# A depthwise convolution taken from GpSimd and shared between TensorE and VectorE

## The chip, the cores and the metric

The kernel runs on one core of a Trainium2 chip. Its engines are TensorE (PE; PEld is its weight load), VectorE (DVE), ScalarE (ACT), GpSimd (POOL) and the queues that issue transfers (SP's and POOL's). The metric is the device time of one execution in microseconds; a kernel is judged by the median of its runs.

## The reference

One inference step of a two-layer decoder trunk, for 256 prompt tokens and 8 samples of one token that share all weights. Layer 0 mixes tokens with a gated MLP over chunks, layer 1 with the convolution module that the change is about; each layer then has cross-attention over 256 memory tokens and a channel mixer (dense, then two of eight experts). Cut to layer 1's token mixer and what lies beside it:

```
def conformer_conv(h, buf, w_pw1, w_dw, b_dw, ln_g, ln_b, w_pw2):
    a, gate = jnp.split(h @ w_pw1, 2, axis=-1)
    c = a * jax.nn.sigmoid(gate)
    ext = jnp.concatenate([buf, c], axis=1)        # 30 earlier rows, then c
    y = causal_depthwise(ext, w_dw) + b_dw         # 31 taps per channel, 1024 channels
    y = jax.nn.silu(layernorm(y, ln_g, ln_b))
    return y @ w_pw2, ext[:, -30:]

def memory_kv(mem, g, w_k, w_v):                   # does not depend on h
    mn = rmsnorm(mem, g)
    return mn @ w_k, mn @ w_v
```

A depthwise convolution mixes no channels: output channel d at token t is the sum over 31 taps j of w_dw[j, d] times ext[t + j, d].

## The kernel before

Activations lie with channels on the 128 partitions, in eight channel tiles (index k, 0 to 7) of 264 columns: 256 prompt tokens and 8 samples. All weights are fp32. To multiply in fp32r, each weight piece (2048 columns a partition, 1 MB) is split in two: ScalarE copies `raw` to `whi` (L936) and VectorE makes `wlo = raw - whi` (L1286); a product is then three matmuls for each pair of tiles (L546 to L548, or L539 to L541 where the tokens are stationary). Three pieces are split ahead; `raw` has six buffers that SP's queue fills when `lo_done` frees them.

There is no scheduler. Each engine has its own program, written out in order, and every engine goes through the same list of pieces: `pieces(stage, count, post)` calls `post(n)` for piece n, which holds the stage's own work, and then `split(n + 3)`. What is written into `post` thus stands in front of the next split on that engine. ScalarE's split of piece n + 3 also waits for TensorE to finish piece n.

Layer 1's convolution goes through these stages. `pw1` (8 pieces) gives gate and value; VectorE writes their gated product c into `ce`, which has 30 columns of padding in front (GpSimd clears them, `pad_done`). `k1` and `v1` (4 pieces each) are the memory's keys and values; they don't need c, and the convolution's prompt part lies beside them. In `k1` VectorE copies each piece out of its banks into `kT`, in `v1` ScalarE copies it into `vm` (L1005). At the start of k1 `memory_lo` (L1373) makes the lower halves of the memory tokens, one per row tile, and TensorE's first piece waits for them one by one.

The taps are shared by channel tile. Tiles 4 to 7 are VectorE's: for each tap one fused multiply-add from `ce` into `cv` (L1622, the first tap of a tile L1619), `conv_part`, four taps of four tiles behind each of the eight pieces. Tiles 0 to 3 are ScalarE's and GpSimd's, two tiles at a time: ScalarE scales a shifted stretch of `ce` by the tap's weight into one of two buffers `tap` (L1126), GpSimd adds it to `cv` (L485). `tap_done` and `tap_added` hand the buffers over. `taps(first, last)` writes two such units behind each of the last five pieces of pw1 and the rest behind the pieces of k1 and v1 (`tap_share`). The samples' taps are VectorE's (`samples_conv`, between k1 and v1).

Then follow, on TensorE, the transposes of the keys (`k_tok`, L568), and the layer norm: `ln_a1` sums `cv` over the channels with eight fp32 matmuls against ones (L560), VectorE subtracts the mean (`layer_norm_a`, L1379 and on), `ln_b1` sums the squares, and the normed, activated tiles feed `pw2`. The small jobs of TensorE go through four banks in turn, numbered in the order of the table `AUX`: job n takes bank 4 + n mod 4 and waits until job n - 4 has been copied out (`aux_free`).

Of the kernel before, what the change touches and what calls it, by code (L numbers as in the profile page):

```python
# [5 lines left out]
F32 = mybir.dt.float32  # L6
# [37 lines left out]
CONV_POOL = 4  # L44
# [69 lines left out]
for _name, _count in (  # L114
    [("vec", 1), ("mem_t", 4), ("x_t", 8), ("ws_t", 2), ("ws_0", 1), ("rms_mix0", 1), ("k_tok0", 4), ("ln_a0", 1), ("ln_b0", 1),
     ("v_smp", 2), ("v_tok", 4), ("mixed", 4)] + [(n + "0", c) for n, c in _ATT]
    + [("rms_ffn0", 1), ("rms_mix1", 1), ("state_t", 4), ("k_tok1", 4), ("ln_a1", 1), ("ln_b1", 1), ("c_tok", 4)]
    + [(n + "1", c) for n, c in _ATT] + [("y_tok", 6), ("route", 1), ("pos", 2)]
):
    AUX[_name] = _n  # L120
    _n += _count
# [10 lines left out]
class Own:  # L132
# [10 lines left out]
    def settle(self, lag=0):  # L143

        if self.count - lag > self.waited:
            self.waited = self.count - lag
            self.eng.wait_ge(self.chain, self.waited)


def build_step(nc, ctx, a, out):  # L150
# [77 lines left out]
    tap = at("tap", [P, 2, 2, TP], F32, e_off + 41920)  # L228
# [58 lines left out]
    gate_done, af_done, glu_done, tap_done, tap_added = (sem(n) for n in ("gate_done", "af_done", "glu_done", "tap_done", "tap_added"))  # L287
# [124 lines left out]
    def _(pool):  # L412
# [62 lines left out]

        for u in range(CONV_POOL // 2 * TAPS):
            pair, j = u // TAPS, u % TAPS
            if j == 0:
                continue
            i = u - pair - 1  # L480
            pool.wait_ge(tap_done, u + 1)
            if i > 0:
                pool.wait_ge(tap_added, i)
            acc = cv[:, 2 * pair:2 * pair + 2, 0:TP]
            pool.tensor_tensor(acc, acc, tap[:, i % 2, :, :], ALU.add).then_inc(tap_added, 1)  # L485
# [24 lines left out]
    def _(pe):  # L510
# [7 lines left out]
        def product(stage, count, hi, lo, ready=None, tokens_stationary=False, start=0):  # L518

            for n in range(FIRST[stage] + start, FIRST[stage] + start + count):
# [28 lines left out]
                mm.then_inc(piece_done, 1)  # L551

# [47 lines left out]
        def memory(i, hi, lo):  # L600
            product(f"v{i}", 4, hi, lo, None, True)
# [128 lines left out]
        for j in range(4):  # L730
            y = aux("state_t", j)
            half, kq = j // 2, j % 2
            for kk in range(4):
                mm = turn(y[:, kk * 120:(kk + 1) * 120], st_in[:, half, (4 * kq + kk) * P:(4 * kq + kk + 1) * P], 4 * STATE)
            mm.then_inc(aux_ready, 1)
        product("k1", 4, xh[:, :, 0:MEM], xl[:, :, 0:MEM], (x_done, XW["mem1"]))
        memory(1, xh[:, :, 0:MEM], xl[:, :, 0:MEM])

        channel_sum("ln_a1", cv, {0: [(samples_done, 1), (tap_added, TAPS - 1)], 4: [(conv_done, 1)],
                                  2: [(tap_added, 2 * (TAPS - 1))]}, (0, 1, 4, 5, 6, 7, 2, 3))  # L740
# [182 lines left out]
    def _(act):  # L923
# [205 lines left out]
        def glu_post(n):  # L1129
            glu_gate(n)  # L1130
            o = n - FIRST["pw1"]
            if o >= 3:
                taps(EARLY * (o - 3), EARLY * (o - 2))

        EARLY = 2
        UNITS = CONV_POOL // 2 * TAPS - 5 * EARLY
# [15 lines left out]
        pieces("k1", 4, tap_share)  # L1152
# [3 lines left out]
        def values_post(n):  # L1156
            values_out(n)
            tap_share(n)
# [3 lines left out]
        act.wait_ge(tap_added, CONV_POOL // 2 * (TAPS - 1))  # L1162
# [112 lines left out]
    def _(dve):  # L1275
# [316 lines left out]
        normed_pieces("pw1", 8, "mix1", glu)  # L1592
# [17 lines left out]
        def conv_part(quarter):  # L1610

            if quarter == 0:
                dve.wait_ge(pad_done, 1)
                dve.wait_ge(glu_done, KT)
            for j in range(4 * quarter, min(4 * quarter + 4, TAPS)):
                for k in range(CONV_POOL, KT):
                    w = vecs[:, k, V_DW + j:V_DW + j + 1]
                    if j == 0:
                        own(dve.tensor_scalar(cv[:, k, 0:TP], ce[:, k, 0:TP], w, vecs[:, k, V_BDW:V_BDW + 1], ALU.mult, ALU.add))  # L1619
                    else:  # L1620
                        own.settle(3)
                        own(dve.scalar_tensor_tensor(out=cv[:, k, 0:TP], in0=ce[:, k, j:j + TP], scalar=w, in1=cv[:, k, 0:TP],  # L1622
# [260 lines left out]
```

## Time and profile before

| | us |
|---|---|
| median of 3 runs | 1945.55 (1941.26 to 1947.16) |
| the profiled execution | 1943.53 |
| its span | 1941.6 |
| busy: TensorE matmuls, VectorE, ScalarE, GpSimd | 1750.8, 1471.8, 1103.7, 125.6 |

TensorE is busy for 90% of the span. The busy share is a mean over stages with different limits; more than half of the span is the experts' work, and layer 1's convolution is a short stretch between 505 and 710 us. All times in the rows below are microseconds from the span's start unless marked ns. In rows in order of time, xN means that N instructions of a kind were merged; the time is then from the first start to the last end, and instructions of one engine overlap a little at their ends, so that the distance from start to start is shorter than a duration. In brackets stands the engine's idle time before the instruction and who ended it. A matmul of plain fp32 has two records, one of fp32r has one.

### The profile page before, as it was taken

The page shows a single profiled execution, that of the slowest core. Times are in us where ns is not written, and L with a number is a line of the kernel's source. Part 1 is how long each engine was busy: PE and PEld are TensorE (multiplying, and loading weights), DVE is VectorE, ACT ScalarE, POOL GpSimd, SP SyncE. Part 2 cuts the span into 40 slices and gives each one's busy share as a digit, 9 for nine tenths or more (in the row PEclk, how much of TensorE's full clock was granted, in tenths as well). Part 3 has the DMA queues.
Part 4 walks back from the last instruction along what each step waited for, and adds up shares of the span by engine and source line. Part 5 has one row for each costly group of instructions (what it writes and reads, how often), then busy time and mean ns, then how long its engine had stood idle before and what let it go on. Part 6 is the DMA issues. An engine that isn't in the chain of part 4 may idle for free.

```text
span 1941.6 us, 25412 instructions
## 1 busy us (share of the span) xinstructions
PE 1750.8 (90%) x9628; PEld 1486.5 (77%) x9628; DVE 1471.8 (76%) x1661; ACT 1103.7 (57%) x1071; POOL 125.6 (6%) x118
## 2 busy tenths in 40 slices
PE   5998989999984279879999999999999999999996
PEld 5998659999984277377878878878878788887884
DVE  5566746665579966656878878879888788887886
ACT  3543344443465534345766767757767577676674
POOL 0000100000066500100000000000000000000000
PEclk8999789999997689789999999999999999999998
DMA  8744725555631246535999989989989899899892
GB/s 257 230 156 167 279 99 162 176 176 183 212 122 62 94 149 215 210 98 198 371 325 338 355 295 359 373 286 369 329 310 374 311 340 376 291 373 352 304 372 106
DMA packets 282774, 492.77 MB, mean 254 GB/s; under 512 B 7712, under 2 KB 99872, under 8 KB 282634
## 3 DMA queue, kind: packets, MB, share of 16 engines
q1 hardware_dynamic: 271946, 449.59, 66.4%
q0 software_dynamic: 10704, 41.48, 5.8%
q8 instruction: 84, 1.38, 0.3%
q14 instruction: 40, 0.33, 0.1%
HBM read 485.57 MB, written 6.41 MB: 253 GB/s over the span
## 4 chain that ended last, share of the span: by engine, by line
PE 80%; DVE 12%; ACT 4%; issue 2%; DMA 2%; SPq 0%; DVEq 0%; ACTq 0%
PE bank L878 15%; PE bank L880 15%; PE bank L879 15%; PE bank L546 8%; PE bank L547 7%; PE bank L548 7%; DVE cv L1622 5%; PE bank L568 2%; PE bank L674 2%; PE bank L560 2%; DVE wlo L1286 2%; ACT whi L1209 1%; PE bank L809 1%; DVE wlo L1737 1%; PE bank L699 1%
## 5 line engine op out<-in xcount | busy, mean ns | idle before, releaser
L1737 DVE TENSOR_TENSOR wlo<-raw,whi 128x2048 fp32r<-128x2048 f32 x333 | 761.8, 2289 | 155.2 <-ACT whi L1209 154.3
L1209 ACT ACTIVATE whi<-raw 128x2048 fp32r<-128x2048 f32 x333 | 638.3, 1917 | 270.0 <-PE bank L880 270.0
L878 PE MATMUL bank<-whi,xeh 128*128 128x512 f32 x896 | 357.1, 399 | 7.9 <-issue 6.0
L880 PE MATMUL bank<-whi,xel 128*128 128x512 f32 x896 | 352.1, 393 | 0.0
L879 PE MATMUL bank<-wlo,xeh 128*128 128x512 f32 x896 | 349.1, 390 | 0.0
L546 PE MATMUL bank<-xh,whi 128*128 128x264 f32 (+1 forms) x1056 | 306.7, 290 | 22.1 <-DVE xl L1358 8.6
L1286 DVE TENSOR_TENSOR wlo<-raw,whi 128x2048 fp32r<-128x2048 f32 (+1 forms) x93 | 210.9, 2267 | 147.6 <-ACT whi L936 147.2
L547 PE MATMUL bank<-xl,whi 128*128 128x264 f32 (+1 forms) x1056 | 303.0, 287 | 0.0
L548 PE MATMUL bank<-xh,wlo 128*128 128x264 f32 (+1 forms) x1056 | 302.8, 287 | 0.0
L936 ACT ACTIVATE whi<-raw 128x2048 fp32r<-128x2048 f32 (+1 forms) x93 | 175.7, 1890 | 166.8 <-PE bank L548 153.7
L546 PEld LDWEIGHTS bank<-xh,whi 128*128 128x128 f32 x1056 | 202.8, 192 | 24.2 <-issue 16.9
L547 PEld LDWEIGHTS bank<-xl,whi 128*128 128x128 f32 x1056 | 203.2, 192 | 0.2
L548 PEld LDWEIGHTS bank<-xh,wlo 128*128 128x128 f32 x1056 | 202.1, 191 | 0.0
L878 PEld LDWEIGHTS bank<-whi,xeh 128*128 128x128 f32 x896 | 168.5, 188 | 43.6 <-issue 8.7
L878 PE MATMUL bank<-whi,hTh 128*128 128x512 f32 x448 | 179.3, 400 | 20.3 <-DVE hTl L1770 20.3
L880 PEld LDWEIGHTS bank<-whi,xel 128*128 128x128 f32 x896 | 168.3, 188 | 37.8
L879 PEld LDWEIGHTS bank<-wlo,xeh 128*128 128x128 f32 x896 | 168.4, 188 | 35.5
L880 PE MATMUL bank<-whi,hTl 128*128 128x512 f32 x448 | 178.6, 399 | 0.0
L879 PE MATMUL bank<-wlo,hTh 128*128 128x512 f32 x448 | 177.3, 396 | 0.0
L878 PEld LDWEIGHTS bank<-whi,hTh 128*128 128x128 f32 x448 | 86.0, 192 | 40.4 <-DVE wlo L1737 21.3
L879 PEld LDWEIGHTS bank<-wlo,hTh 128*128 128x128 f32 x448 | 86.0, 192 | 19.0
L880 PEld LDWEIGHTS bank<-whi,hTl 128*128 128x128 f32 x448 | 85.6, 191 | 19.3
(298 smaller groups left out, 2080.1 us busy)
## 6 DMA issues: line engine op xcount, KB each, us to landing
raw<-in_moe_w_gate SPq DMA_DIRECT2D x112, 1024.0 KB, 5.8
raw<-in_moe_w_up SPq DMA_DIRECT2D x112, 1024.0 KB, 5.9
raw<-in_moe_w_down SPq DMA_DIRECT2D x112, 1024.0 KB, 5.7
kv<-in_cache_mem_k POOLq DMA_DIRECT2D x16, 1024.0 KB, 6.0
raw<-in_b_w_pw SPq DMA_DIRECT2D x12, 1024.0 KB, 5.4
raw<-in_ffn_w_gate SPq DMA_DIRECT2D x11, 1024.0 KB, 5.3
raw<-in_ffn_w_up SPq DMA_DIRECT2D x11, 1024.0 KB, 5.3
raw<-in_w_xk SPq DMA_DIRECT2D x8, 1024.0 KB, 10.5
```

What stands on the lines that cost most here:

```text
L546: pe.matmul(y, w_hi[:, cols], x_hi, start=first, stop=False)
L547: pe.matmul(y, w_hi[:, cols], x_lo, start=False, stop=False)
L548: mm = pe.matmul(y, w_lo[:, cols], x_hi, start=False, stop=last)
L560: mm = pe.matmul(y[:, 0:T], ones[:, :], src[:, k, :], start=(k == order[0]), stop=(k == order[-1]))
L878: pe.matmul(y[:, :], x_hi, w_hi, start=first, stop=False)
L879: pe.matmul(y[:, :], x_hi, w_lo, start=False, stop=False)
L880: mm = pe.matmul(y[:, :], x_lo, w_hi, start=False, stop=last)
L936: act.activation(whi[:, n % SPLIT, 0:w], raw[:, n % RAW, 0:w], ACT.Copy).then_inc(hi_done, 1)
L1209: act.activation(whi[:, p % SPLIT, :], raw[:, p % RAW, :], ACT.Copy).then_inc(hi_done, 1)
L1286: dve.tensor_tensor(wlo[:, n % SPLIT, 0:w], raw[:, n % RAW, 0:w], whi[:, n % SPLIT, 0:w].bitcast(F32), ALU.subtract).then_inc(lo_done, 1)
L1622: own(dve.scalar_tensor_tensor(out=cv[:, k, 0:TP], in0=ce[:, k, j:j + TP], scalar=w, in1=cv[:, k, 0:TP], op0=ALU.mult, op1=ALU.add))
L1737: dve.tensor_tensor(wlo[:, p % SPLIT, :], raw[:, p % RAW, :], whi[:, p % SPLIT, :].bitcast(F32), ALU.subtract).then_inc(lo_done, 1)
```

## The change

GpSimd has no part in the convolution any more. Tiles 5, 6 and 7 go to TensorE (`PE_CONV`): for each tap ScalarE makes a 128 by 128 diagonal matrix of the tap's weights, by scaling the identity (`diags`, a ring of eight in `diag`), and TensorE multiplies it with the shifted stretch of `ce`, summing the 31 taps in one bank (`conv_share`); ScalarE then copies the bank to `cv` and adds the bias. These matmuls are plain fp32. The 93 units of tile and tap are spread over the eight pieces of k1 and v1, 11 or 12 behind each product. Tiles 0 to 4 are VectorE's, 155 taps, of which 20 stand behind the last five pieces of pw1 and the others behind the pieces of k1 and v1. Before a tap VectorE waits for the previous tap of the same tile (`own.until`). The sums of `ln_a1` take tiles 5, 6, 7 first. Three jobs `pconv` come into the table `AUX` before `k_tok1`, which renumbers the banks of later jobs.

```
-CONV_POOL = 4
+PE_CONV = (5, 6, 7)
+DIAGS = 8
+def conv_units():
+    out, at = [], {k: 0 for k in range(KT - len(PE_CONV))}
+    for j in range(TAPS):
+        for k in range(4):
+            out.append((k, j))
+        if j >= 3:
+            out.append((4, j - 3))
+    out += [(4, j) for j in range(TAPS - 3, TAPS)]
+    return out
+CONV = conv_units()
+EARLY = 4
+PE_UNITS = [(k, j) for k in PE_CONV for j in range(TAPS)]
+def pe_share(o):
+    return PE_UNITS[len(PE_UNITS) * o // 8:len(PE_UNITS) * (o + 1) // 8]
...
-    + [("rms_ffn0", 1), ("rms_mix1", 1), ("state_t", 4), ("k_tok1", 4), ("ln_a1", 1), ("ln_b1", 1), ("c_tok", 4)]
+    + [("rms_ffn0", 1), ("rms_mix1", 1), ("state_t", 4), ("pconv", len(PE_CONV)), ("k_tok1", 4), ("ln_a1", 1), ("ln_b1", 1), ("c_tok", 4)]
...
-    tap = at("tap", [P, 2, 2, TP], F32, e_off + 41920)
+    diag = at("diag", [P, DIAGS, P], F32, e_off + 41920)
...
-        for u in range(CONV_POOL // 2 * TAPS):
-            pair, j = u // TAPS, u % TAPS
-            if j == 0:
-                continue
-            i = u - pair - 1
-            pool.wait_ge(tap_done, u + 1)
-            if i > 0:
-                pool.wait_ge(tap_added, i)
-            acc = cv[:, 2 * pair:2 * pair + 2, 0:TP]
-            pool.tensor_tensor(acc, acc, tap[:, i % 2, :, :], ALU.add).then_inc(tap_added, 1)
...
                 mm.then_inc(piece_done, 1)
+                if post is not None:
+                    post(n)
...
+        def conv_share(n):
+            for k, j in pe_share(n - FIRST["k1"]):
+                u = PE_UNITS.index((k, j))
+                if j == 0:
+                    conv_bank[k] = aux("pconv", PE_CONV.index(k))
+                pe.wait_ge(diag_done, u + 1)
+                mm = pe.matmul(conv_bank[k][:, 0:TP], diag[:, u % DIAGS, :], ce[:, k, j:j + TP], start=(j == 0),
+                               stop=(j == TAPS - 1))
+                mm.then_inc(aux_ready if j == TAPS - 1 else diag_used, 1)
+        def memory(i, hi, lo, post=None):
+            product(f"v{i}", 4, hi, lo, None, True, post=post)
...
-        product("k1", 4, xh[:, :, 0:MEM], xl[:, :, 0:MEM], (x_done, XW["mem1"]))
-        memory(1, xh[:, :, 0:MEM], xl[:, :, 0:MEM])
-        channel_sum("ln_a1", cv, {0: [(samples_done, 1), (tap_added, TAPS - 1)], 4: [(conv_done, 1)],
-                                  2: [(tap_added, 2 * (TAPS - 1))]}, (0, 1, 4, 5, 6, 7, 2, 3))
+        product("k1", 4, xh[:, :, 0:MEM], xl[:, :, 0:MEM], (x_done, XW["mem1"]), post=conv_share)
+        memory(1, xh[:, :, 0:MEM], xl[:, :, 0:MEM], post=conv_share)
+        channel_sum("ln_a1", cv, {5: [(samples_done, 1), job_out("pconv", 0)], 6: [job_out("pconv", 1)],
+                                  7: [job_out("pconv", 2)], 0: [(conv_done, 1)]}, (5, 6, 7, 0, 1, 2, 3, 4))
...
-        def taps(first, last):
-            for u in range(first, last):
-                pair, j = u // TAPS, u % TAPS
-                i = u - pair - 1
-                if u == 0:
-                    act.wait_ge(pad_done, 1)
-                if j == 0:
-                    act.wait_ge(glu_done, 2 * pair + 2)
-                elif i >= 2:
-                    act.wait_ge(tap_added, i - 1)
-                for kk in range(2):
-                    k = 2 * pair + kk
-                    src, w = ce[:, k, j:j + TP], vecs[:, k, V_DW + j:V_DW + j + 1]
-                    if j == 0:
-                        ins = act.activation(cv[:, k, 0:TP], src, ACT.Identity, bias=vecs[:, k, V_BDW:V_BDW + 1], scale=w)
-                    else:
-                        ins = act.activation(tap[:, i % 2, kk, :], src, ACT.Copy, scale=w)
-                ins.then_inc(tap_done, 1)
...
-        def tap_share(n):
-            o = n - FIRST["k1"]
-            taps(5 * EARLY + UNITS * o // 8, 5 * EARLY + UNITS * (o + 1) // 8)
-        normed_pieces("pw1", 8, "mix1", glu_post)
...
+        def diag_free(u):
+            q = u // TAPS
+            return (aux_ready, AUX["pconv"] + q + 1) if u % TAPS == TAPS - 1 else (diag_used, u - q + 1)
+        def diags(n):
+            for k, j in pe_share(n - FIRST["k1"]):
+                u = PE_UNITS.index((k, j))
+                if u >= DIAGS:
+                    act.wait_ge(*diag_free(u - DIAGS))
+                act.activation(diag[:, u % DIAGS, :], ident[:, :], ACT.Copy,
+                               scale=vecs[:, k, V_DW + j:V_DW + j + 1]).then_inc(diag_done, 1)
+                if j == TAPS - 1:
+                    q = PE_CONV.index(k)
+                    act.wait_ge(aux_ready, AUX["pconv"] + q + 1)
+                    act.activation(cv[:, k, 0:TP], job_bank("pconv", q)[:, 0:TP], ACT.Identity,
+                                   bias=vecs[:, k, V_BDW:V_BDW + 1]).then_inc(job_out("pconv", q)[0], 1)
+        normed_pieces("pw1", 8, "mix1", glu_gate)
...
-            tap_share(n)
+            diags(n)
         pieces("v1", 4, values_post)
         keys_out(1, kst1)
-        act.wait_ge(tap_added, CONV_POOL // 2 * (TAPS - 1))
...
+        def conv_part(first, last):
+            for k, j in CONV[first:last]:
+                w = vecs[:, k, V_DW + j:V_DW + j + 1]
+                if j == 0:
+                    own(dve.tensor_scalar(cv[:, k, 0:TP], ce[:, k, 0:TP], w, vecs[:, k, V_BDW:V_BDW + 1], ALU.mult, ALU.add))
+                else:
+                    own.until(conv_done_at[k])
+                    own(dve.scalar_tensor_tensor(out=cv[:, k, 0:TP], in0=ce[:, k, j:j + TP], scalar=w, in1=cv[:, k, 0:TP],
+                                                 op0=ALU.mult, op1=ALU.add))
+                conv_done_at[k] = own.count
+        def glu_post(n):
+            glu(n)
+            o = n - FIRST["pw1"]
+            if o == 3:
+                dve.wait_ge(pad_done, 1)
+            if o >= 3:
+                dve.wait_ge(glu_done, 4 + 2 * ((o - 3) // 2))
+                conv_part(EARLY * (o - 3), EARLY * (o - 2))
+        normed_pieces("pw1", 8, "mix1", glu_post)
...
-        def conv_part(quarter):
-            if quarter == 0:
-                dve.wait_ge(pad_done, 1)
-                dve.wait_ge(glu_done, KT)
-            for j in range(4 * quarter, min(4 * quarter + 4, TAPS)):
-                for k in range(CONV_POOL, KT):
-                    w = vecs[:, k, V_DW + j:V_DW + j + 1]
-                    if j == 0:
-                        own(dve.tensor_scalar(cv[:, k, 0:TP], ce[:, k, 0:TP], w, vecs[:, k, V_BDW:V_BDW + 1], ALU.mult, ALU.add))
-                    else:
-                        own.settle(3)
-                        own(dve.scalar_tensor_tensor(out=cv[:, k, 0:TP], in0=ce[:, k, j:j + TP], scalar=w, in1=cv[:, k, 0:TP],
-                                                     op0=ALU.mult, op1=ALU.add))
...
-            conv_part(n - FIRST["k1"])
+            o, left = n - FIRST["k1"], len(CONV) - 5 * EARLY
+            conv_part(5 * EARLY + left * o // 8, 5 * EARLY + left * (o + 1) // 8)
 
```

The instructions as they now stand, at three places. On VectorE, from the last piece of pw1 to the first split in k1 (`wlo` is the split, `xl` memory_lo, `kT` the copies of k1's first piece, `cv` the taps), before:

```order
L1286 TENSOR_TENSOR wlo<-raw,whi 128x2048 [waits hi_done]
L1373 SCALAR_TENSOR_TENSOR xl<-memT,vecs,xh 128x256 [waits mh_done] x8
L1308 COPY kT<-bank 128x256 [waits tile0_done]
L1308 COPY kT<-bank 128x256 [waits piece_done]
L1619 TENSOR_SCALAR cv<-ce,vecs 128x256 [waits glu_done,pad_done]
L1619 TENSOR_SCALAR cv<-ce,vecs 128x256 x3
L1622 SCALAR_TENSOR_TENSOR cv<-ce,vecs,cv 128x256 [waits dve_own] x12
L1286 TENSOR_TENSOR wlo<-raw,whi 128x2048 [waits hi_done]
```

and now:

```order
L1615 TENSOR_SCALAR cv<-ce,vecs 128x256 [waits glu_done]
L1618 SCALAR_TENSOR_TENSOR cv<-ce,vecs,cv 128x256 [waits dve_own] x3
L1302 TENSOR_TENSOR wlo<-raw,whi 128x2048 [waits hi_done]
L1389 SCALAR_TENSOR_TENSOR xl<-memT,vecs,xh 128x256 [waits mh_done] x8
L1324 COPY kT<-bank 128x256 [waits tile0_done]
L1324 COPY kT<-bank 128x256 [waits piece_done]
L1618 SCALAR_TENSOR_TENSOR cv<-ce,vecs,cv 128x256 [waits dve_own] x16
L1302 TENSOR_TENSOR wlo<-raw,whi 128x2048 [waits hi_done]
```

The first taps have moved in front of the last split of pw1, ahead of memory_lo; behind the first piece of k1 stand 16 taps as before, of five tiles instead of four.

On TensorE, at the end of the first piece of k1 (the three kinds of matmul of a product, and the diagonal ones, whose bank is the first of `pconv`), before:

```order
L546 MATMUL bank<-xh,whi 128x256
L547 MATMUL bank<-xl,whi 128x256
L548 MATMUL bank<-xh,wlo 128x256
L546 MATMUL bank<-xh,whi 128x256 [waits bank2_evac,lo_done]
L547 MATMUL bank<-xl,whi 128x256
L548 MATMUL bank<-xh,wlo 128x256
```

and now:

```order
L564 MATMUL bank<-xh,whi 128x256
L565 MATMUL bank<-xl,whi 128x256
L566 MATMUL bank<-xh,wlo 128x256
L629 MATMUL bank<-ce,diag 128x256 [waits diag_done,aux3_free]
L629 MATMUL bank<-ce,diag 128x256 [waits diag_done] x10
L564 MATMUL bank<-xh,whi 128x256 [waits bank2_evac,lo_done]
L565 MATMUL bank<-xl,whi 128x256
L566 MATMUL bank<-xh,wlo 128x256
```

Eleven matmuls, each with a wait for its own diagonal, have come between two products that followed each other.

On ScalarE, beside the first two pieces of v1 (`vm` is the copy of a piece's values), before:

```order
L1126 ACTIVATE tap<-ce,vecs 128x256 [waits tap_added]
L1126 ACTIVATE tap<-ce,vecs 128x256
L1126 ACTIVATE tap<-ce,vecs 128x256 [waits tap_added]
L1126 ACTIVATE tap<-ce,vecs 128x256
L936 ACTIVATE whi<-raw 128x2048 [waits piece_done,raw5_landed]
L1005 ACTIVATE vm<-bank 128x256 [waits tile0_done]
L1005 ACTIVATE vm<-bank 128x256 [waits piece_done]
L1126 ACTIVATE tap<-ce,vecs 128x256 [waits tap_added]
L1126 ACTIVATE tap<-ce,vecs 128x256
L1126 ACTIVATE tap<-ce,vecs 128x256 [waits tap_added]
```

and now:

```order
L1038 ACTIVATE vm<-bank 128x256 [waits tile0_done,vm_out]
L1038 ACTIVATE vm<-bank 128x256 [waits piece_done]
L1152 ACTIVATE diag<-ident,vecs 128x128 [waits diag_used] x12
L969 ACTIVATE whi<-raw 128x2048 [waits piece_done,raw5_landed]
L1038 ACTIVATE vm<-bank 128x256 [waits tile0_done]
L1038 ACTIVATE vm<-bank 128x256 [waits piece_done]
L1152 ACTIVATE diag<-ident,vecs 128x128 [waits diag_used] x4
L1157 ACTIVATE cv<-bank,vecs 128x256 [waits aux_ready]
L1152 ACTIVATE diag<-ident,vecs 128x128 [waits diag_used] x7
L969 ACTIVATE whi<-raw 128x2048 [waits piece_done,raw0_landed]
```

Where scaled taps waited for GpSimd, diagonals wait for TensorE to have used the one eight units back; the copy of a finished channel out of its bank stands between the diagonals of two channels; and the split of the next piece still comes last.

## Rows read from the trace of the kernel before

**Rows 1.** Stages: stretch, length, PE, PEld, DVE, ACT, POOL busy, PEclk, DMA, GB/s

```profile
509.00:550.50 41.50, 41.50 (x345) 41.44 (x344) 25.97 (x34) 24.30 (x37) 11.20 (x8) 1.00 0.53 178
...
556.60:566.40 9.80, 8.19 (x50) 7.77 (x51) 6.73 (x10) 6.17 (x15) 7.28 (x6) 0.77 0.35 110
566.40:687.60 121.20, 55.91 (x369) 52.21 (x367) 117.52 (x163) 59.48 (x112) 69.55 (x48) 0.72 0.25 84
687.60:709.00 21.40, 13.55 (x64) 11.54 (x65) 14.01 (x31) 11.55 (x23) 0.21 (x1) 0.76 0.05 18
```

**Rows 2.** The chain of waits from 500 to 720 us, shares by line

```profile
by line: DVE cv L1622 39.9%; DVE wlo L1286 11.1%; PE bank L546 7.8%; PE bank L547 7.5%; PE bank L548 7.4%; PE bank L560 6.7%; DVE xl L1373 2.8%; issue 1.7%; ACT whi L936 1.7%; ACT tap L1126 1.5%; DVE cv L1606 1.4%; DVE cv L1645 1.3%; DVE sq
```

**Rows 3.** VectorE in order of time: start, length, engine, line, operation, tiles

```profile
566.47 0.42 DVE L1308 COPY kT<-bank 128x256 f32<-128x256 f32 x1 [2.43 <-PE bank L548]
...
575.05 0.75 DVE L1308 COPY kT<-bank 128x256 f32<-128x256 f32 x2
575.72 19.07 DVE L1622 SCALAR_TENSOR_TENSOR cv<-ce,vecs,cv 128x256 f32<-128x256 f32 x16
...
615.50 2.28 DVE L1286 TENSOR_TENSOR wlo<-raw,whi 128x2048 fp32r<-128x2048 f32 x1
...
618.37 6.41 DVE L1622 SCALAR_TENSOR_TENSOR cv<-ce,vecs,cv 128x256 f32<-128x256 f32 x16
...
626.90 2.69 DVE L1599 TENSOR_TENSOR sq<-se,vecs 128x248 f32<-128x248 f32 x8
...
635.46 15.29 DVE L1622 SCALAR_TENSOR_TENSOR cv<-ce,vecs,cv 128x256 f32<-128x256 f32 x16
```

**Rows 4.** Three lines, duration in ns: least, median, most; first and last start

```profile
L1622 DVE SCALAR_TENSOR_TENSOR cv<-ce,vecs,cv x120: 468/473/1520, 568.1 to 681.4; 128x256 f32<-128x256 f32 x120
...
L485 POOL TENSOR_TENSOR cv<-cv,tap x60: 1261/1276/6972, 525.7 to 670.6; 128x512 f32<-128x512 f32 x60
...
L1373 DVE SCALAR_TENSOR_TENSOR ml<-memT,vecs,mh x8: 479/479/480, 25.9 to 28.7; 128x256 fp32r<-128x256 f32 x8
```

**Rows 5.** Two pieces of the chain of waits, TensorE in the first attention

```profile
208.81 6.92 PE bank L666 x32
219.43 20.53 PE bank L674 x24
```

**Rows 6.** Four stretches of the two attentions, columns as in rows 1

```profile
218.00:219.40 1.40, 1.35 (x4) 0.27 (x2) 1.40 (x9) 1.40 (x5) 0.00 (x0) 1.00 0.86 298
...
222.00:224.00 2.00, 2.00 (x4) 0.94 (x3) 2.00 (x13) 0.00 (x0) 0.23 (x1) 0.50 1.02 408
...
796.00:800.00 4.00, 3.66 (x10) 2.93 (x10) 2.10 (x7) 3.60 (x9) 0.00 (x0) 0.50 0.13 51
800.00:804.00 4.00, 4.00 (x20) 3.54 (x19) 2.73 (x6) 1.54 (x3) 0.00 (x0) 0.99 0.00 0
```

**Rows 7.** TensorE alone in k1: stretch, length, busy, PEclk, DMA share, GB/s

```profile
566.40:582.50 16.10, 16.10 (x139) 1.00 0.20 67
```

**Rows 8.** ScalarE in order of time: vm, taps, split, k_tok

```profile
605.05 0.82 ACT L1005 ACTIVATE vm<-bank 128x256 f32<-128x256 f32 x2
605.77 1.69 ACT L1126 ACTIVATE tap<-ce,vecs 128x256 f32<-128x256 f32 x4
...
613.32 1.89 ACT L936 ACTIVATE whi<-raw 128x2048 fp32r<-128x2048 f32 x1
...
671.67 2.03 ACT L950 ACTIVATE kst<-bank 128x512 f32<-128x512 f32 x4
```

**Rows 9.** Waits of ScalarE from 500 to 710 us: sum, times, longest

```profile
ACT tap L1126 <- POOL cv L485: 27.9, 35, 6.3
```

**Rows 10.** Eight channel sums in order of time, in pw1

```profile
505.75 3.72 PE L560 MATMUL bank<-sq,ones 128*128 128x264 f32 x16
```

**Rows 11.** The chain of waits at the start of the layer norm

```profile
681.96 5.63 PE bank L560 x12
687.61 0.45 DVE stat L1379
```

More of the change, by code:

```diff
@@ L143, in settle, with until @@
     def settle(self, lag=0):
-        if self.count - lag > self.waited:
-            self.waited = self.count - lag
-            self.eng.wait_ge(self.chain, self.waited)
+        self.until(self.count - lag)
+    def until(self, count):
+        if count > self.waited:
+            self.waited = count
+            self.eng.wait_ge(self.chain, count)
 def build_step(nc, ctx, a, out):
@@ L286, in build_step @@
     samples_done, lnx_done, rsum_done = sem("samples_done"), sem("lnx_done"), sem("rsum_done")
-    gate_done, af_done, glu_done, tap_done, tap_added = (sem(n) for n in ("gate_done", "af_done", "glu_done", "tap_done", "tap_added"))
+    gate_done, af_done, glu_done, diag_done, diag_used = (
+        sem(n) for n in ("gate_done", "af_done", "glu_done", "diag_done", "diag_used"))
     y_stored = sem("y_stored")
@@ L516, in aux, with product @@
             return bank[4 + n % 4]
-        def product(stage, count, hi, lo, ready=None, tokens_stationary=False, start=0):
+        def product(stage, count, hi, lo, ready=None, tokens_stationary=False, start=0, post=None):
             for n in range(FIRST[stage] + start, FIRST[stage] + start + count):
@@ L598, in _ @@
         pe.matmul(aux("ws_0")[:, 0:KT], ones[0:1, :], ws_in[0:1, :, 0], start=True, stop=True).then_inc(aux_ready, 1)
-        def memory(i, hi, lo):
-            product(f"v{i}", 4, hi, lo, None, True)
+        conv_bank = {}
+        def conv_share(n):
[9 more added lines that the diff above has]
+            product(f"v{i}", 4, hi, lo, None, True, post=post)
             pe.wait_ge(*stage_out(f"k{i}", 4))
@@ L1106, in _ @@
         glu_gate = gated(ACT.Sigmoid, False)
-        def taps(first, last):
-            for u in range(first, last):
-                pair, j = u // TAPS, u % TAPS
-                i = u - pair - 1
-                if u == 0:
-                    act.wait_ge(pad_done, 1)
-                if j == 0:
-                    act.wait_ge(glu_done, 2 * pair + 2)
-                elif i >= 2:
-                    act.wait_ge(tap_added, i - 1)
-                for kk in range(2):
-                    k = 2 * pair + kk
-                    src, w = ce[:, k, j:j + TP], vecs[:, k, V_DW + j:V_DW + j + 1]
-                    if j == 0:
-                        ins = act.activation(cv[:, k, 0:TP], src, ACT.Identity, bias=vecs[:, k, V_BDW:V_BDW + 1], scale=w)
-                    else:
-                        ins = act.activation(tap[:, i % 2, kk, :], src, ACT.Copy, scale=w)
-                ins.then_inc(tap_done, 1)
[L1129 to L1136, printed above, removed]
-        def tap_share(n):
-            o = n - FIRST["k1"]
-            taps(5 * EARLY + UNITS * o // 8, 5 * EARLY + UNITS * (o + 1) // 8)
-        normed_pieces("pw1", 8, "mix1", glu_post)
+        def diag_free(u):
[14 more added lines that the diff above has]
+        normed_pieces("pw1", 8, "mix1", glu_gate)
         act.wait_ge(piece_done, FIRST["k1"])
@@ L1151, in _ @@
                            ACT.Copy).then_inc(job_out("state_t", j)[0], 1)
-        pieces("k1", 4, tap_share)
+        pieces("k1", 4, diags)
         act.wait_ge(vm_out, 16)
@@ L1590, in glu @@
                 dve.tensor_tensor(se[:, f, :, STATE], af[:, slot, TP:T], sg[:, slot, TP:T], ALU.mult).then_inc(glu_done, 1)
-        normed_pieces("pw1", 8, "mix1", glu)
+        conv_done_at = {}
+        def conv_part(first, last):
[17 more added lines that the diff above has]
+        normed_pieces("pw1", 8, "mix1", glu_post)
         memory_lo(1, xh, xl, x_done)
```

## The prediction

> **What bounds the kernel now.** I read the table by stages first [rows 1]. The change touches the stretch from 556.6 to 687.6 us, where the products k1 and v1 of the memory and the convolution lie side by side. Before it, in pw1, TensorE is busy 41.50 of 41.50 us; after 566.4 it is busy 55.91 of 121.20 us, while VectorE is busy 117.52. So the stage belongs to VectorE, and the chain of waits agrees: from 500 to 720 us its largest single line is the tap instruction of the convolution, L1622, with 39.9% [rows 2], 87.8 us for 120 taps, 0.73 each. Next I read VectorE in order of time [rows 3]: a share of 16 taps stands between the split of one weight piece and the next, and the same 16 instructions take 6.41 us in one place, 19.07 in another. The statistics of the line say it too, 468 ns at least and 1520 at most [rows 4]. What differs is GpSimd: the 19.07 us (1.19 a tap) lie beside its additions of 1.276 us, and in the 6.41 us (0.40 a tap) it had nothing to add, since ScalarE waited for TensorE and fed it no scaled taps.
>
> **The change part by part.**
>
> *GpSimd's 60 additions go.* VectorE then pays 0.40 us a tap everywhere. What GpSimd still does here is issue stores.
>
> *VectorE, 155 taps instead of 124.* Twenty go into pw1, four behind each of its last five pieces: 1.6 us a time, where VectorE is busy only 25.97 of 41.50 us and TensorE never waits [rows 1]. I cost the first sixteen at nothing; their cover is that wlo is made three pieces ahead. The last four lie on the path to k1; against their 1.6 us stand the last gating instructions, which also ran beside GpSimd, and I let the two cancel (bound: 1.6 us late). Then memory_lo, L1373, starts at 556.6 as now. Its eight instructions took 6.3 us beside GpSimd, until 562.9; the same line at the program's start, alone, starts eight in 2.8 us, 0.40 each [rows 4], so 3.2 us. The first piece of k1 ends 3.1 us sooner: 566.4, where its second copy was released [rows 3], becomes 563.3.
>
> The other 135 taps cost 54.0 us. Beside them, up to the last tap, VectorE has 7 splits, 2.20 us from start to next start (15.4), the kT copies, four pairs at 0.67 (2.7), and the samples' convolution, 8.6 us from 626.90 to 635.46 [rows 3] though partly beside GpSimd: 80.7 us, so 644.0 if it never waits. In k1 it waits about 1 us a piece for the next product, three times: 647.
>
> *TensorE, 93 new matmuls.* The trace of before has no diagonal weights, but the same form: fp32, 128 by 128 against 256 columns, each with its own weights, in the scores, L666: 16 matmuls (two records each) in 6.92 us, 0.433 each [rows 5], at the upper clock level [rows 6]. 93 are 40.3 us. The products of k1 run 139 records in 16.10 us [rows 7], 0.116 each, so a piece of 48 is 5.6 us, and seven pieces after the first 39.2. Bounds for a diagonal matmul: 0.43 below; above, twice that at the lower level (a tie to the nearest row: same form, same level, so 0.433).
>
> *ScalarE.* 124 scalings of 128x256 go, 93 of 128x128 come. The short form is not in the trace. Four of the long take 1.69 us, 0.40 apart; a split of 2048 columns is 1.89 [rows 8]. The slope between them, about 1.80 less 0.40 over 1792 columns, is 0.78 ns, so my estimate is 0.30 us (bounds 0.20 and 0.40). That is under TensorE's 0.433, so ScalarE doesn't set the pace while the ring of eight diagonals has room. It does in two places. In v1 the diagonals of a share stand behind the copies of that piece's values, so none is built ahead: TensorE finishes the piece, then waits for the second vm copy (0.4 [rows 8]), the first diagonal (0.3) and the hand-overs (0.2): 0.9 us, four times, 3.6 us. And at the ends of channels 5 and 6 ScalarE waits for the last matmul, copies the bank out, and only then makes the next diagonal: 1.0 us, twice, 2.0 us. These waits take the place of the taps' waits for GpSimd, 27.9 us [rows 9], which were not on the chain where VectorE was the later.
>
> *The end of the stage.* TensorE ends its last share at 563.3 + 40.3 + 39.2 + 3.6 + 2.0 = 648.4, so beside VectorE's 647 it is late next. Then ScalarE copies the third channel's bank (0.4), splits a piece (1.8) and copies k_tok 0 (0.5 [rows 8]), with hand-overs 3.0 us; ln_a1 needs that bank. Its eight fp32 sums take 3.7 us at the upper level [rows 10] if TensorE keeps it over the short pause; now the last six took 5.63 [rows 11]. layer_norm_a starts at 648.4 + 3.0 + 3.7 + 0.1 = 655.2 instead of 687.61 [rows 11]: 32.4 us sooner. From there on the order of work is the same; the banks of later jobs are only renumbered, and the loads keep their releases. The profiled execution took 1943.53 us, 1941.6 of it the span: 1911.1. The median of the runs is 2.0 us above the profiled one, which would make 1913; I say 1912.
>
> The Trainium skill, TensorE: Matmul & The Clock Gate, section The cost: per-tile semaphore tail, would charge about 26 ns for each increment, and every one of the 93 matmuls makes one: an estimate of 2.4 us more, 1914. The trace does not show the cost: L674, whose every matmul increments, has its records 20.53 / 24 = 0.855 us apart for 512 columns at half the clock [rows 5, 6], and four times L666's 0.216 is 0.865.
>
> **The rivals.**
>
> *The clock stays at its lower level.* L674 ran at 0.50 [rows 6] though it and the scores had kept TensorE busy from 208.81 without a gap [rows 5]; so a stream can fall with no pause in it, and no row shows diagonal weights at either level. Then a share's price doubles to 80.6 us, seven products to at most 78.4, and with 563.3, the waits (5.6), 3.0, and sums of 7.4 layer_norm_a starts at 738: 51 us later than now, 1996. It decides from about 1.4 times the forecast's price of the stage's TensorE work, 83 us, whose extra third is the whole gain. Against it: p times V, L699, the form of the diagonal matmuls, began at 0.50 at 796 and was at 0.99 from 800 on [rows 6], and the scores held 1.00. I give it 5%.
>
> The Trainium skill, the same page, section Why this matters for your kernels, names idle gaps between bursts as what costs the clock; by that rule a stage that loses its long gaps keeps the upper level and the forecast stands at 1912. L674 is a stream without gaps that fell all the same, so the rule doesn't close the rival.
>
> *Diagonals cost TensorE more.* Every one of the 93 has a wait in front of its weights, and no fp32 row here waits for its weights one by one. If a hand-over of 0.2 us is exposed each time, that is 18.6 us; if only where the ring is empty, in the four v1 shares (47 matmuls), 9.4. For it: ScalarE's price is an estimate. Against: in k1 eight of each share's twelve are ready early. 1918 to 1934, at the middle 1926: 18%.
>
> *VectorE is late after all.* Were taps 0.47 (the whole duration of one, without overlap [rows 4]), 135 would be 63.5, VectorE would end at 656.5, and with the five sums behind it (2.3) layer_norm_a starts at 659: 1916. The 6.41 us speak against it; it lies inside the forecast's own range.
>
> *More is gained.* TensorE stays warm, so that ln_b1 and the start of pw2, which now run at 0.76 [rows 1], also speed up, and hand-overs are shorter: 6 to 12 us, 1900 to 1906: 9%.
>
> *Nothing happens.* The gain is paid back by loads that come closer together: twelve pieces of 1 MB in 92 us would be 137 GB/s, against 178 in pw1 without a wait [rows 1]: 2%.
>
> **How the numbers follow.** Forecast 1912, its own range 1905 to 1919: 66%. Dearer diagonals 18%, more gained 9%, the lower clock 5%, nothing 2%. The range 1901 to 1932 leaves out the lower clock, no change, and the ends of the two neighbours, 1 in 10. The runs of before spread over 0.3%, which is about what a measurement can tell from no change. Faster by more: 66 + 18 + 9 = 93, less one for diagonals dearer than their upper end: 0.92. Within it 0.03. Slower 0.05.
>
> **What would show it.** Taps on VectorE all near 0.47 us long and 0.40 apart, none at 1.5. TensorE busy above 85% from the end of the first k1 piece to its last diagonal matmul, at a clock of 1.00, the diagonal matmuls' records 0.22 us apart, with gaps of about 1 us behind each v1 piece and at the two changes of channel. TensorE's last diagonal matmul just behind VectorE's last tap, both near 648. It is wrong where the clock there stays near 0.5, where every diagonal has a gap in front of it, or where what stands behind layer_norm_a gets longer.

## The result and the profile after

The changed kernel takes 1928.41 us in the median of 5 runs (1928.28 to 1932.16), beside 1945.55 for the kernel before on the same chip. The ratio is 0.9918, 95% interval 0.9896 to 0.9940: faster, but by 16 to 17 us (under 1%) where 33.5 were forecast. The profiled execution took 1932.16, its span 1930.4.

The stage itself did nearly what was forecast. First the stages of the changed kernel, columns as in [rows 1]:

```profile
505.00:549.90 44.90, 44.90 (x361) 44.38 (x360) 33.10 (x52) 19.45 (x18) 0.00 (x0) 1.00 0.60 197
555.40:564.30 8.90, 8.33 (x49) 8.36 (x50) 3.62 (x10) 4.24 (x13) 0.00 (x0) 0.66 0.35 121
564.30:657.50 93.20, 87.11 (x555) 79.49 (x553) 80.53 (x175) 48.16 (x109) 1.48 (x2) 1.00 0.28 92
657.50:676.00 18.50, 11.84 (x53) 10.19 (x54) 13.58 (x30) 9.23 (x21) 0.00 (x0) 0.76 0.31 107
```

Where [rows 1] had 121.20 us with TensorE busy for 55.91 of them at a clock of 0.72, there are 93.20 now, TensorE busy for 87.11 at 1.00. pw1 still has no gap in TensorE.

The chain of waits through the stage (start, length, what), which answers to [rows 2, 11]:

```profile
564.31 4.75 PE bank L629 x22
...
585.63 3.47 PE bank L629 x16
589.15 0.34 issue
589.49 0.40 ACT diag L1152
589.89 0.14 issue
590.03 1.53 PE bank L629 x6
...
608.15 0.38 ACT vm L1038
608.53 0.30 ACT diag L1152
608.88 5.45 PE bank L629 x24
...
650.84 0.35 issue
651.19 1.90 ACT whi L969
653.63 3.84 PE bank L580 x16
657.49 0.45 DVE stat L1395
```

The taps (L1622 before) have left the chain; it is TensorE's now. Eleven diagonal matmuls take 4.75 us, 0.432 each. At a change of channel TensorE stands from 589.15 to 590.03, behind a piece of v1 from 608.15 to 608.88. layer_norm_a starts at 657.49 instead of 687.61.

VectorE's tap line (its statistics, as in [rows 4]) and, in order of time, ScalarE's first share of diagonals in v1:

```profile
L1618 DVE SCALAR_TENSOR_TENSOR cv<-ce,vecs,cv x150: 473/478/485, 533.3 to 647.3; 128x256 f32<-128x256 f32 x150
```

```profile
608.43 3.60 ACT L1152 ACTIVATE diag<-ident,vecs 128x128 f32<-128x128 f32 x12
```

No tap is longer than 485 ns, where [rows 4] had 1520. A diagonal costs ScalarE 0.30 us.

So 30.1 us were gained by 657.49, but the span fell only 11.2. The first down matmul of every second expert, which waits for VectorE's hTl, is a mark that shows where the rest went. Two of its first four starts, in TensorE's timeline of before:

```profile
1005.37 0.76 PE L878 MATMUL bank<-whi,hTh 128*128 128x512 f32 x1 [4.58 <-DVE hTl L1770]
...
1267.29 0.47 PE L878 MATMUL bank<-whi,hTh 128*128 128x512 f32 x1 [4.58 <-DVE hTl L1770]
```

and of after:

```profile
975.12 0.76 PE L911 MATMUL bank<-whi,hTh 128*128 128x512 f32 x1 [4.58 <-DVE hTl L1795]
...
1246.23 0.77 PE L911 MATMUL bank<-whi,hTh 128*128 128x512 f32 x1 [4.58 <-DVE hTl L1795]
```

| from, to | before | after | given back |
|---|---|---|---|
| layer_norm_a to the first | 317.76 | 317.63 | -0.1 |
| first to second | 261.92 | 271.11 | 9.2 |
| second to third | 262.40 | 268.64 | 6.2 |
| third to fourth | 259.46 | 260.11 | 0.7 |
| fourth to the end of the span | 152.45 | 155.42 | 3.0 |

What stands behind layer_norm_a takes 18.9 us longer. 15.4 of them lie 450 to 750 us behind the stage, in code that the change does not touch. TensorE's first pass over the experts is a loop, run three times, two experts a time; the first two intervals hold its two jumps back. TensorE in order of time around the first of them, before:

```profile
1150.27 0.39 PE L899 MATMUL bank<-oel,st 128*8 128x512 f32 x1
1153.49 0.50 PE L878 MATMUL bank<-whi,xeh 128*128 128x512 f32 x1 [2.83 <-issue]
```

and after:

```profile
1121.48 0.39 PE L932 MATMUL bank<-oel,st 128*8 128x512 f32 x1
1124.63 0.79 PE L911 MATMUL bank<-whi,xeh 128*128 128x512 f32 x1 [2.76 <-issue]
...
1126.50 0.63 PE L912 MATMUL bank<-wlo,xeh 128*128 128x512 f32 x1
1130.11 0.59 PE L913 MATMUL bank<-whi,xel 128*128 128x512 f32 x1 [2.98 <-issue]
```

"issue" is time in which an engine waits for nothing that the profile shows. Before, TensorE pauses once at the jump. After, it pauses, runs five matmuls, and pauses again. Its clock, in four stretches there (columns as in [rows 1]), after:

```profile
1118.00:1121.80 3.80, 3.74 (x16) 2.08 (x14) 3.54 (x4) 2.50 (x3) 0.00 (x0) 1.00 1.03 370
1124.70:1127.10 2.40, 2.40 (x5) 1.74 (x6) 2.40 (x5) 0.00 (x0) 0.00 (x0) 0.50 1.01 374
1130.20:1138.00 7.80, 7.80 (x23) 6.07 (x23) 2.29 (x1) 1.91 (x1) 0.00 (x0) 0.50 0.02 6
1138.50:1142.00 3.50, 3.50 (x17) 2.85 (x16) 1.04 (x2) 1.92 (x1) 0.00 (x0) 1.00 0.90 288
```

and before:

```profile
1153.60:1157.00 3.40, 3.40 (x17) 2.65 (x17) 2.31 (x4) 0.45 (x1) 0.00 (x0) 1.00 1.05 385
1157.00:1164.00 7.00, 7.00 (x34) 5.85 (x34) 4.25 (x3) 3.91 (x3) 0.00 (x0) 1.00 0.31 85
```

From 1124.7 to 1138, that is already behind the first pause, TensorE is granted 0.50 (1.2 GHz); before, the same stretch behind the jump was granted 1.00. Half of the 10.2 busy us at 0.50 is 5.1, which with the second pause of 2.98 makes 8.1 of the 9.2.

What is fetched there is the program. One of the page's two queues of instruction transfers moved 1.41 MB in 86 packets, 16.4 KB each:

```profile
q8 instruction: 86, 1.41, 0.3%
```

Read in steps of half a microsecond, one such packet lies in 1122.0 to 1122.5 and the next in 1127.5 to 1128.0, and TensorE goes on some 2.6 us behind each. Before, the packets lie at 1150.5 and 1156.5; TensorE goes on behind the first, and nothing waits for the second. Further on in the loop, from 1131.5 to 1375.0, a packet comes every 27 us in the mean (22 to 32). The trace has 2478 instructions of TensorE from one jump to the next (experiment 5 was worked out with 2465), and a round without second pauses takes 262 us: 9.5 a us, so a packet holds about 256.

### The profile page after: what moved, and what is told of

Same layout as the page of the kernel before. It is cut to its first block, busy times and chain, and to the rows that moved or that the text cites. A ratio compares the mean times of both kernels' runs of the same rounds, so it can differ in the third digit from the quotient of the medians.

```text
span 1930.4 us, 25672 instructions
## 1 busy us (share of the span) xinstructions
PE 1796.8 (93%) x9814; PEld 1523.8 (79%) x9814; DVE 1437.6 (74%) x1692; ACT 1080.0 (56%) x1043; POOL 35.6 (2%) x58
## 3 DMA queue, kind: packets, MB, share of 16 engines
q8 instruction: 86, 1.41, 0.3%
HBM read 485.57 MB, written 6.41 MB: 255 GB/s over the span
## 4 chain that ended last, share of the span: by engine, by line
PE 86%; DVE 6%; ACT 3%; issue 2%; DMA 2%; SPq 0%; DVEq 0%; ACTq 0%
PE bank L911 16%; PE bank L913 15%; PE bank L912 15%; PE bank L564 8%; PE bank L565 8%; PE bank L566 8%; PE bank L588 2%; PE bank L629 2%; PE bank L580 2%; ACT whi L1225 1%; PE bank L842 1%; PE bank L707 1%; DVE wlo L1762 1%; PE bank L732 1%; DMA raw<-in_w_xk 1%
## 5 line engine op out<-in xcount | busy, mean ns | idle before, releaser
L911 PE MATMUL bank<-whi,xeh 128*128 128x512 f32 x896 | 360.4, 402 | 7.7 <-issue 5.7
L913 PE MATMUL bank<-whi,xel 128*128 128x512 f32 x896 | 353.6, 395 | 7.0 <-issue 7.0
L911 PEld LDWEIGHTS bank<-whi,xeh 128*128 128x128 f32 x896 | 169.7, 189 | 50.5 <-issue 15.9
L911 PE MATMUL bank<-whi,hTh 128*128 128x512 f32 x448 | 182.1, 407 | 20.3 <-DVE hTl L1795 20.3
L913 PEld LDWEIGHTS bank<-whi,xel 128*128 128x128 f32 x896 | 169.4, 189 | 39.4
L913 PE MATMUL bank<-whi,hTl 128*128 128x512 f32 x448 | 179.7, 401 | 0.0
L911 PEld LDWEIGHTS bank<-whi,hTh 128*128 128x128 f32 x448 | 87.1, 194 | 40.4 <-DVE wlo L1762 21.3
L913 PEld LDWEIGHTS bank<-whi,hTl 128*128 128x128 f32 x448 | 86.9, 194 | 20.7
L912 PEld LDWEIGHTS bank<-wlo,hTh 128*128 128x128 f32 x448 | 87.0, 194 | 18.9
```

Of the source, the lines that this page charges most:

```text
L911: pe.matmul(y[:, :], x_hi, w_hi, start=first, stop=False)
L912: pe.matmul(y[:, :], x_hi, w_lo, start=False, stop=False)
L913: mm = pe.matmul(y[:, :], x_lo, w_hi, start=False, stop=last)
```

## The experiments

Three theories for the 18.9 us: the place of TensorE's program (P), weight loads that come late (D), chance (V). Two added waits make one instruction: the changed kernel's page counts 25672 instructions, that of experiment 1, with 60 waits more, 25702.

**1. The changed kernel, the loop's top moved.**

```
         mm.then_inc(aux_ready, 1)
+        for _ in range(60):
+            pe.wait_ge(consts, 2)
         pe.wait_ge(mask_done, 1)
```

Expected: 

> The changed kernel with 60 waits for a count reached long ago, 30 instructions, put into TensorE's program in front of the experts' loop, where TensorE stands idle for 9.8 us. Theory P (place of the program): at each of the two jumps back to the loop's top TensorE waits about 2.8 us for the block of its program that holds the top, as before; in the changed kernel the top lies five matmuls in front of a block's end, so TensorE waits a second time for the next block, and its clock falls behind the double pause. Thirty instructions further on the top lies behind that end: the second pauses (2.98 and 4.06 us) go, the clock stays at 1.00 there, and the time falls by 12 to 15 us, to about 1914. Rival D (transfers): the pauses come from weight loads that arrive late now that the stage before is shorter; 60 waits change nothing, about 1928 with two pauses at each place. Rival V (chance): the pauses come and go from one execution to the next; no shift that repeats.

Measured: 1912.6 us, ratio to before 0.9839 (0.9810 to 0.9867). The waits of TensorE from 850 us on (sum, times, longest) have one pause for each jump (the two added lines shift the numbers, so L913 here is L911 of the changed kernel, the loop's first matmul):

```profile
PE bank L913 <- issue: 5.7, 2, 2.9
```

where the changed kernel had four:

```profile
PE bank L913 <- issue: 7.0, 2, 4.1
PE bank L911 <- issue: 5.7, 2, 2.9
```

The clock stays at 1.00 behind both jumps, here the first:

```profile
1122.70:1126.00 3.30, 3.30 (x16) 2.56 (x17) 2.22 (x4) 0.39 (x1) 0.00 (x0) 1.00 1.04 389
```

The two intervals are 262.80 and 262.78. From layer_norm_a to the end it takes 1253.4 us; before took 1254.0, after 1272.9. Thirty instructions that do nothing gave back 15.8 us. D falls, since the loads are the same and the pauses went; V falls, since the six runs (1911.7 to 1918.6) and the changed kernel's five (1928.3 to 1932.2) don't meet.

**2. The changed kernel without the jump.**

```
-            with pe.Fori(0, EXPERTS // 2 - 1) as q:
+            for q in range(EXPERTS // 2 - 1):
```

(in TensorE's first pass alone). Expected: 

> The changed kernel, TensorE's first pass over the experts written out instead of looped three times (the other engines keep their loops). Theory P: no jump back, so the first pauses (2.76 and 2.91 us) go as well as the second (2.98 and 4.06) and the low clock behind them; 14 us for the second pauses with what follows them and 6 for the first: 1908. Rival D (late weights): TensorE's order of work is the same, so the loads and the time stay, 1928. Rival V: no shift that repeats.

Measured: 1910.75, ratio 0.9832 (0.9803 to 0.9861). All four pauses are gone, but those at the jumps themselves, which experiment 1 had left, are worth 2 us and not 6: at both places TensorE now waits 1.7 us for VectorE's split of a weight piece. Why that split comes later there was not followed further.

**3. The kernel before, its loop's top put where the changed kernel has it.** The same lines with `range(238)`. Expected: 

> The kernel before with 238 such waits, 119 instructions, at the same place in TensorE's program. 93 diagonal matmuls with their weights in two passes each and three waits are 375 instructions, 119 more than one block of 256, so the loop's top now lies in its block where the changed kernel has it. Theory P: a second pause of about 3 us, five matmuls behind the top, at each of the two jumps back, the clock at 0.50 for some 8 to 10 us behind it, and 10 to 15 us more: 1957, although no convolution has been touched. Rivals D and V: 1945.5, one pause of 2.8 to 3.1 us at each jump as now.

Measured: 1957.73, ratio 1.0068 (1.0042 to 1.0094). The waits of TensorE from 850 us on (L880 is the loop's first matmul here):

```profile
PE bank L882 <- issue: 6.2, 2, 3.2
...
PE bank L880 <- issue: 5.6, 2, 2.8
```

The second pauses stand behind the fifth matmul of the loop, as in the changed kernel, the clock is at 0.50 there, and the two intervals grow to 269.50 and 272.55, by 17.7 us together in these two profiles. Of the 12.8 us between the medians, up to 2.8 are the waits' own price (TensorE's gap in the routing is 12.62 instead of 9.80). P is shown from both sides.

**4. The kernel before without the jump.** The edit of 2. Expected: 

> The kernel before with TensorE's first pass over the experts written out. Theory P: its single pauses of 2.83 and 3.12 us go, 1939 to 1940. Rivals D and V: 1945.5.

Measured: 1933.86, ratio 0.9944 (0.9924 to 0.9963), against about 1945. The pauses are gone; the first two intervals are 259.53 and 259.50, 5.3 us less together. Another 5.3 us of its profile were already there at 1000 us, which the edit does not explain: executions of the kernel before on that chip spread from 1937 to 1952.

**5. The kernel before, 17 instructions fewer in front of the loop.** The lines of 1 with `range(204)`. Expected: 

> The kernel before with 204 waits, 102 instructions, at the same place in TensorE's program: 17 instructions fewer than the 119 that gave the double pause, so that 17 more of the loop's instructions, about 8 matmuls, stand between its top and the block's end. Theory P with a second block that comes a fixed time behind the first: 17 instructions at 9.4 a us (2465 instructions of the loop in 262 us) are 1.8 us more work in front of the second pause, which shrinks from 3.0 to about 1.2 us, about 8 matmuls later; time 1946 to 1954, by what the clock does behind it. Rival: the pause is all or nothing (a block that is fetched only when it is needed), 3 us again, only later, and 1957 as with 119.

Measured: 1950.7, ratio 1.0028 (1.0008 to 1.0047). TensorE in order of time behind the first jump:

```profile
1150.85 0.79 PE L880 MATMUL bank<-whi,xeh 128*128 128x512 f32 x1 [2.84 <-issue]
...
1156.13 0.96 PE L820 MATMUL bank<-ident,sf 128*128 128x128 f32 x3
```

and the clock between:

```profile
1150.90:1156.10 5.20, 5.20 (x12) 3.96 (x13) 2.34 (x4) 0.00 (x0) 0.00 (x0) 0.50 0.74 274
```

The second pause did not shrink to 1.2 us, it went altogether. The price had been worked out at the full clock; here the clock fell behind the first pause alone, twelve matmuls took 5.2 us, and the second block was there in time. "All or nothing" is out too, since a block fetched on demand would have shown its pause later. That the time lies in the expected range is luck: the two intervals grew by 3.8 us each, to 265.71 and 266.25, without a second pause.

For a second block that comes a fixed time behind the first speak the eight double pauses in the profiles of the changed kernel and of experiments 3, 6 and 8. The matmul behind the second pause starts 5.3 to 5.8 us after the one behind the first each time, though the five matmuls between ran at 1.00 in two of them (second pauses of 4.06 and 4.12 us) and at 0.50 in six (2.78 to 3.32). So the length of the work between the loop's top and the block's end decides.

**6. The changed kernel, ScalarE's order in the stage.** Seven diagonals ahead of the copies of v1's values, a finished channel's bank behind six diagonals of the next:

```
+                if i == DIAGS - 1 and between is not None:
+                    between(n)
+                if late and u % TAPS == DIAGS - 2:
+                    bank_out()
...
-            values_out(n)
-            diags(n)
+            diags(n, values_out)
```

Expected: 

> The changed kernel, ScalarE in another order in the stage: in v1 seven diagonals of a share are built ahead of the copies of the piece's values, and a finished channel's bank is copied out only behind six diagonals of the next channel. The forecast's waits of TensorE for ScalarE there (four in v1, measured 0.73 each, two at the changes of channel, 0.88 each: 4.7 us) should go, and VectorE, whose last tap ends at 647.8 against TensorE's last diagonal at 650.8, is late next: layer_norm_a about 3 us sooner, 654.5 instead of 657.5, and the time 1925 to 1926. TensorE's program keeps its length, so by theory P both double pauses stay. Rival: the copies of the values, now later, hold up the next piece; no gain, 1928.

Measured: 1919.45, ratio 0.9875 (0.9852 to 0.9897), 9.0 us less than the changed kernel, three times the gain that was expected. The waits for diagonals in the changed kernel, from 555 to 660 us:

```profile
PE bank L629 <- ACT diag L1152: 4.9, 6, 0.9
```

have no row any more, and the chain at the stage's end reads

```profile
625.03 5.18 PE bank L629 x24
635.87 5.20 PE bank L629 x24
641.47 1.90 ACT whi L969
...
643.91 3.84 PE bank L580 x16
647.77 0.44 DVE stat L1405
```

From the start of the first diagonal matmul to the end of the last it is 79.9 us instead of 86.5: 4.7 for the waits, 1.6 because the shares take 40.2 us and not 41.7 once the ring is not empty (twelve of v1 5.18 instead of 5.45), and the rest in the products. VectorE does not hold layer_norm_a back, as I had thought: its last tap now ends at 642.6 instead of 647.8, 3.2 us of it because the stage starts sooner and 2.0 because it waits less for TensorE's pieces in k1 and for ScalarE's last split. But it has no waits left to lose in v1: from 592.9 to its last tap it is busy nearly without a gap, and it ends behind TensorE's last diagonal (641.1). That end is covered by the 2.8 us in which ScalarE hands on, and by the sums, which take TensorE's tiles first. A further 3.2 us lie in front of the stage (first diagonal at 561.14, not 564.31), partly the clock in k1's first piece, and differ between executions.

**7. Both together (6 and 2).** Expected: 

> The order of ScalarE of the run before and TensorE's first pass over the experts written out, together. The two gains lie in different stages and should add: 1910.75 less 3 is 1908. Rival: as in the stage itself, what one gives back comes up as a wait elsewhere, 1911.

Measured: 1904.91, ratio 0.9795 (0.9772 to 0.9818), the fastest version: 40 us under the kernel before. The order of 6 is worth 5.8 us here; the gains of 2 and 6 alone, 17.7 and 9.0 us, add up to 23.5 and not quite to their sum.

**8. The changed kernel, GpSimd given work of no use.**

```
+        own(pool.memset(idle[:, :, :, :], 0.0))
+        for _ in range(60):
+            own.settle()
+            own(pool.tensor_tensor(idle[:, 0, :, :], idle[:, 0, :, :], idle[:, 1, :, :], ALU.add))
```

Expected: 

> The changed kernel with 60 additions of 128x512 put on GpSimd from the end of pw1 on, on data of their own that nobody uses, one behind the other. If it is the neighbour alone that made the taps dear (contention), 60 times 1.28 us, 77 us, hold taps of 1.19 us instead of 0.40: about 64 taps, 50 us more on VectorE, layer_norm_a at about 705 instead of 657.5, time about 1976. Rival: the 1.19 us came from the handing over between ScalarE, GpSimd and VectorE; then the taps stay at 0.40 and the time at 1928.

Measured: 1969.82 in one run, layer_norm_a at 701.2. Statistics of the two lines:

```profile
L1625 DVE SCALAR_TENSOR_TENSOR cv<-ce,vecs,cv x150: 467/484/1514, 532.0 to 695.8; 128x256 f32<-128x256 f32 x150
```

```profile
L511 POOL TENSOR_TENSOR idle<-idle x60: 1280/1337/3514, 551.8 to 641.3; 128x512 f32<-128x512 f32 x60
```

and VectorE's first share of taps in order of time, which takes 6.41 us alone:

```profile
570.70 21.80 DVE L1625 SCALAR_TENSOR_TENSOR cv<-ce,vecs,cv 128x256 f32<-128x256 f32 x16
```

Nothing is handed over here, and the taps beside the additions are at 1514 ns again: layer_norm_a comes 43.7 us later, where 47.5 had been worked out. It is the neighbour alone.

## Why the prediction was wrong

The direction was right, the change half of the one forecast. By its steps:

- *"VectorE then pays 0.40 us a tap everywhere."* Right: seventeen in 6.81 us, and dear again in experiment 8.
- *TensorE and ScalarE in the stage.* Nearly right. The first piece of k1 ended at 564.3 (forecast 563.3): memory_lo was done at 558.6 instead of 562.9, but TensorE ran the piece at a mean clock of 0.66. The terms behind it, measured and in brackets forecast: diagonal matmuls 41.7 us (40.3), seven products 40.1 (39.2), waits in v1 4 x 0.73 (0.9), changes of channel 2 x 0.88 (1.0); the last diagonal ended at 650.8 (648.4). ScalarE's 0.30 us a diagonal was exact.
- *"TensorE ends its last share at 648.4, so beside VectorE's 647 it is late next."* The times came out near (650.8 and 647.8). But VectorE's 647 held waits for TensorE, and these shrink when TensorE is sooner (experiment 6): a better order on ScalarE was worth 6.5 us in the stage, where 3 were expected.
- *layer_norm_a 32.4 us sooner.* 30.1.
- *"From there on the order of work is the same; the banks of later jobs are only renumbered, and the loads keep their releases."* **This is the step that failed.** It put what stands behind layer_norm_a at no change because the order of work stays. The order was the same and the loads were not late, yet the 32.4 us were not carried to the end: what stands behind layer_norm_a took 1272.9 us and not 1254.0. The 93 matmuls, in two passes with their own weights each, and three waits put 375 instructions in front of the experts' loop (the pages have 9814 matmul records and as many weight loads instead of 9628, 372 together, and the waits are not among them). That moved the loop's top to five matmuls in front of the end of a block of the program, and at each jump back TensorE waited for two blocks one after the other. With 30 idle instructions more, the same kernel takes 1253.4 us there and 1912.6 in all; the forecast was 1912. So the stage's gain was lost neither to a new wait on another engine nor to contention.
- *The rivals.* The lower clock in the stage: no, 1.00 throughout. Dearer diagonals: only 1.4 us. "Nothing", by loads closer together: no. "More is gained", by a warmer start of pw2: no, 0.76 there as before. None of them lay in the experts' loop, and the one that came true was not among them, although the kernel before shows the single pause of 2.83 us at the jump. The prediction did say that it would be wrong "where what stands behind layer_norm_a gets longer".

The Trainium skill, Runtime: NRT & Kernel Launch, section Instruction fetch mechanics, says that a program is fetched in blocks of 16 KiB, 256 instructions, in sequence, and that a taken branch whose target is not held must fetch the target's block first. The packets of 16.4 KB, the 256 instructions between them and the pause at each jump agree. The same section of the Trainium skill has the price of crossing a block's boundary as mostly hidden; here it is not where a boundary follows closely on a jump (2.78 to 4.12 us).

Open: when the clock falls at these jumps. Behind a single pause, or the first of two, it was at 0.50 at the changed kernel's first jump (pause of 2.76 us), at both in experiments 3, 5 and 8 and at the second in 6, but at 1.00 in the kernel before (2.83 and 3.12), in experiment 1, at the changed kernel's second jump and at the first in 6; so the length of the pause doesn't decide it. Behind each second pause looked at it was at 0.50. How much of the 15.4 us is the clock's fall without the second pause is therefore not shown; experiment 5 has 3.8 us a jump for it.

Open too: 2.6 of the 3.0 us at the end of the span. They lie in the last expert's down matmuls, where TensorE is granted 0.69 in the 5.5 us from 1902.56, and 1.00 in the kernel before. The 0.69 comes back in experiments 6 and 8, which leave TensorE's program as it is, and in 5; in 1, 2, 3, 4 and 7 it is 1.00. No pause stands there that the others lack, so the cause isn't shown.

## What to carry to other kernels

Where an engine runs a loop, as TensorE does here, instructions added in front of it, even far in front, move the loop's top against the blocks in which its program is fetched: look for "issue" pauses at the jumps in the trace before, and give such a change a price of either sign (here 16 us on 1.9 ms). Try a few idle instructions in front of the loop, or write it out, before judging a change by its total. And where two engines end at nearly the same time, ask how much of the later one's time is waiting for the other: that part goes when the other is sped up.

## What was not expected of the hardware

- At a jump back TensorE stands still for 2.8 to 3.1 us; the packet with the next block follows the first by 5.5 to 6 us, so five matmuls (1.2 to 2.2 us) in front of a block's end were followed by a second pause of 2.8 to 4.1 us, and 5.2 us of work by none.
- An addition of 128x512 on GpSimd with data of its own lengthens a tap of 128x256 on VectorE from 0.48 to as much as 1.51 us and is itself 1.34 us long in the median.
- Diagonal fp32 matmuls that each wait for a semaphore run 0.432 us apart, as the scores without such waits did (0.433, [rows 5]); each also counts up a semaphore, and the 2.4 us that the prediction estimated for this don't show.
